# Result rows of two expert slots per token added up in DRAM by accumulating scatters, in the last stage of a mixture-of-experts encoder step

## Chip, cores and metric

The kernel runs on one core of one Trainium2 chip, as one launch. The metric is the device time of that core in microseconds (us). The time of the kernel before is the median of three runs.

## What is computed

One step of a one-layer encoder over 512 prompt frames and 32 sample frames (544 tokens of 1024 numbers, float32). A state-space branch and a pooling branch are mixed (not touched here), then comes a mixture of 32 experts, of which each token uses two:

```
combine = jnp.sum(jax.nn.one_hot(eidx, N_EXPERTS, dtype=jnp.float32) * wk[..., None], axis=1)
for e in range(N_EXPERTS):
    h = jax.nn.silu(xn @ w_gate[e]) * (xn @ w_up[e])
    y = y + combine[:, e:e + 1] * (h @ w_down[e]).astype(jnp.float32)
return x + y.reshape(b, l, dm).astype(x.dtype)
...
return _rmsnorm(x, g_final), ...
```

The output is the norm of x + y, times g_final.

## The kernel before

**Stages.** Up to about 290 us the mixers run (lines 1614 to 1749 on TensorE), then the output product and the router (L1809 to L1898), and from 370 us the expert stage. It works on one expert at a time. An expert has 64 slots of tokens; 544 tokens with two experts each over 32 experts are 34 used slots on average. Slots that are not used carry a row number past the end of the table, and the indirect DMAs drop them. One token row of 1024 numbers is handled as two half rows of 512, so a tile `rows[n]` is 128 half rows (64 slots, two halves) of 2 KB.

**Each expert.** GpSimd gathers the half rows of the expert's tokens from `x2_rows` in DRAM (`gather`, L687; the profile calls the tensor x_rows). TensorE transposes them (`turn_x`, L1916), multiplies by gate and up weights (`gate_up`, L1924), transposes the product (`turn_gate_up`, L1933) and multiplies by the down weights (`down`, L1941). VectorE adds the token row, so `rows[n]` then holds weight * y + the row that was gathered (`result`, L1547, which signals `y_ready`). GpSimd scatters this tile to DRAM (L703). `rows` has five buffers (`ROW_BUFS`), so the gather for expert e + 4 waits for the scatter of expert e - 1.

**Weights.** 2 MB each of gate, up and down weights of every expert stream in through SyncE's queue into a ring of 11 places (`load`, L495). Each load waits for the product that frees its place. Those of the last three experts are split into quarters (gate and up, L547) and halves (down, L551), in the same queue order.

**Two tables.** `y_parts` in DRAM has 2 x 2048 rows. A token's first choice of expert writes its two half rows in the first part, its second choice in the second part. `row_no` numbers them. No row is written twice. Ten DMAs from GpSimd's queue write zeros there early (L617). The last expert (31) isn't scattered: its rows stay in `rows[1]` and are picked onto tokens by a product with a 0/1 matrix (`pick`, L2032).

**Last stage.** `y_all` says that GpSimd has issued all 31 scatters. SyncE then waits for the landing of all of them, and loads the rows back tile by tile in the order 4, 0, 1, 2, 3 (`END_ORDER`; tile 4 has the 32 sample rows, the others 128), both parts side by side, 2048 numbers a token (L568). GpSimd adds the two parts (L748, `pair_sum`). For tiles 4 and 0 (`SUMMED`) VectorE adds the picked rows of the last expert from PSUM (L1580); for tiles 1, 2, 3 TensorE adds the sum into PSUM by a product with the identity (`add`, L2024). Then follow for each tile the square sum and root on ScalarE (L950, L953), and on VectorE five small steps (L971, L1588, L976, L1590) and the scaling (L1592), and the store by SyncE (L573).

Of the kernel before, what the change touches and what calls it, by code (L numbers as in the profile page):

```python
# [15 lines left out]
ALU = mybir.AluOpType  # L16
ACT = mybir.ActivationFunctionType
F32 = mybir.dt.float32
# [3 lines left out]
P = 128  # L22
D = 1024
SEQ, DEC = 512, 32
NT = SEQ + DEC
TT = 5
ROWS = [128, 128, 128, 128, 32]
OUT_ORDER = (4, 0, 1, 2, 3)
END_ORDER = (4, 0, 1, 2, 3)
SUMMED = (4, 0)  # L30
PAIRED = (4, 0, 1, 2, 3)
END_BANK = (2, 4, 6, 0, 0)
# [11 lines left out]
F = 512  # L44
# [6 lines left out]
PART = 2048  # L51
SKIP = 16384 + 1536
ROW_BUFS = 5
# [100 lines left out]
def encoder_step(nc, a, out):  # L154
    ctx = ExitStack()
    with ctx:
# [3 lines left out]
        x2_rows = nc.dram_tensor("x2_rows", (2 * NT, F), F32).ap()  # L160
        y_parts = nc.dram_tensor("y_parts", (2 * PART, F), F32).ap()
        ov_rows = nc.dram_tensor("ov_rows", (NOV, 4), F32).ap()
# [3 lines left out]
        def sem(name):  # L166
            return ctx.enter_context(nc.semaphore(name))
# [58 lines left out]
        zeros = at(O_Z, D)  # L226
# [19 lines left out]
        rows = [at(o, F) for o in (O_XG, O_XG + F, O_YSB, O_YSB + F, O_GU + F)]  # L246
# [98 lines left out]
        y_back = [sem(f"y_back{i}") for i in range(TT)]  # L345
        parts_zeroed, token_no_ready, picks_ready = sem("y_parts_zeroed"), sem("token_no_ready"), sem("picks_ready")
        g_spread, g_ready = sem("g_final_spread"), sem("g_final_ready")
        pair_sum, picked, rows_summed = sem("pair_sum"), sem("last_rows_picked"), sem("rows_summed")
        sum_done, final_ready = sem("sum_done"), sem("final_ready")
# [72 lines left out]
        def _(sp):  # L422
# [141 lines left out]
            for n in range(ROW_BUFS):  # L564
                sp.wait_ge(y_stored[n], 16 * scatters(n))
            by_token = y_parts.rearrange("(k t h) n -> t k (h n)", k=2, h=2)
            for i in END_ORDER:
                sp.dma_start(y_end[i][:ROWS[i]].rearrange("p (k n) -> p k n", k=2),  # L568
                             by_token[i * P:i * P + ROWS[i]]).then_inc(y_back[i], 16)
# [9 lines left out]
        def _(pool):  # L579
# [32 lines left out]
            span = 9 * F  # L612
            for k in range(2):
                by_part = y_parts[k * PART:k * PART + 9 * P].rearrange("(p n) c -> p (n c)", p=P)
                for c in range(0, span, D):
                    w = min(D, span - c)
                    pool.dma_start(by_part[:, c:c + w], zeros[:, 0:w]).then_inc(parts_zeroed, 16)  # L617

# [15 lines left out]
            pool.wait_ge(rows_zeroed, 16)  # L634
            pool.wait_ge(parts_zeroed, 16 * 10)
            pool.wait_ge(h_ready_y, 2)
# [29 lines left out]
            for odd in range(2):  # L666
                for k in range(2):
# [4 lines left out]
                      allow_small_or_imprecise_dtypes=True)  # L672
            pool.iota(row_no, pattern=[[2 * P, TT], [PART, 2]], base=1, channel_multiplier=2,
                      allow_small_or_imprecise_dtypes=True)
# [21 lines left out]
            for e in range(NE - 1):  # L696
                n = e + ROW_BUFS - 1
                if e == NE - 2:
                    pool.wait_ge(gu_done, NE - 1)
                    pool.iota(token_no, pattern=[[1, NT]], base=0, channel_multiplier=0,  # L700
                              allow_small_or_imprecise_dtypes=True).then_inc(token_no_ready, 1)
                pool.wait_ge(y_ready, e + 1)
                pool.indirect_dma_start(  # L703
                    out=y_parts, out_offset=bass.IndirectOffsetOnAxis(ap=y_row[:, e:e + 1], axis=0),
                    in_=rows[e % ROW_BUFS], in_offset=None, bounds_check=2 * PART - 1,
                    oob_is_err=False).then_inc(y_stored[e % ROW_BUFS], 16)
                if ROW_BUFS <= n < NE:
                    pool.wait_ge(y_stored[n % ROW_BUFS], 16 * (n // ROW_BUFS))
                    gather(n)
# [15 lines left out]
            def more(i, n):  # L725
                for half in range(2):
# [9 lines left out]
                pool.indirect_dma_start(  # L736
                    out=y_parts, out_offset=bass.IndirectOffsetOnAxis(ap=ov_y_row, axis=0),
                    in_=rows[0], in_offset=None, bounds_check=2 * PART - 1, oob_is_err=False).then_inc(ov_y, 16)
                pool.wait_ge(ov_y, n * 16)
# [4 lines left out]
            pool.sem_inc(y_all, 1)  # L744
            for i in PAIRED:
                y_i = y_end[i][:ROWS[i]]
                pool.wait_ge(y_back[i], 16)
                pool.tensor_tensor(y_i[:, 0:D], y_i[:, 0:D], y_i[:, D:2 * D], ALU.add).then_inc(pair_sum, 1)  # L748

# [207 lines left out]
        def _(dve):  # L957
# [227 lines left out]
            k = 1  # L1185
# [389 lines left out]
            for n, i in enumerate(SUMMED):  # L1575
                r = ROWS[i]
                dve.wait_ge(pair_sum, n + 1)
                dve.wait_ge(picked, n + 1)
                y_i = y_end[i][:r, 0:D].rearrange("p (h n) -> p h n", h=2)
                dve.tensor_tensor(y_i, ps[:r, END_BANK[i]:END_BANK[i] + 2, :], y_i, ALU.add).then_inc(rows_summed, 1)  # L1580
# [16 lines left out]
        def _(pe):  # L1597
# [444 lines left out]
            for i in END_ORDER[len(SUMMED):]:  # L2042
                if i == 3:
                    pe.wait_ge(rows_summed, 1)
                pick(i)
            for i in END_ORDER[len(SUMMED):]:
                pe.wait_ge(pair_sum, PAIRED.index(i) + 1)
                add(i, y_end[i][:, 0:D]).then_inc(sum_done, 1)
# [28 lines left out]
```

## Time and profile before

| | |
|---|---|
| median of 3 runs | 858.08 us (857.83 to 858.25) |
| profiled execution, own time | 856.64 us |
| its span in the trace | 855.0 us |
| outside the span | 1.64 us |
| TensorE matmul busy | 771.2 us, 90% |
| VectorE, ScalarE, GpSimd busy | 315.8, 137.6, 163.5 us |
| granted TensorE clock, mean | 0.97 |
| DMA | 255.63 MB, of them 17.43 MB on GpSimd's queue (q0) |

The span is what the trace covers; the execution's own time is 1.64 us more. Busy times overlap, so that they don't add up to the span. L703 is line 703 of the kernel before. "x32" behind a row counts instructions; one float32 product in the program is two of them on TensorE.

### The profile page before, as it was taken

What the parts mean: (1) busy time and instruction counts of PE and PEld (TensorE: products, weight loads), DVE (VectorE), ACT (ScalarE), POOL (GpSimd) and SP (SyncE); (2) the same over time, 40 slices, a digit from 0 to 9 for tenths busy, and PEclk for the clock granted to TensorE, in tenths of its full rate; (3) what the DMA queues carried; (4) which work ended last, traced back from release to release, by engine and by line L of the source; (5) the groups of instructions that cost most, each with busy time, mean ns of one, the idle gap of its engine ahead of it and who ended that gap; (6) DMA issues with size and microseconds to landing.
All of it is one profiled execution on the core that took longest, in us unless ns stands there. A gap on an engine that the chain in (4) does not pass through costs nothing.

```text
span 855.0 us, 9619 instructions
## 1 busy us (share of the span) xinstructions
PE 771.2 (90%) x3716; PEld 425.0 (50%) x3717; DVE 315.8 (37%) x825; ACT 137.6 (16%) x275; POOL 163.5 (19%) x255
## 2 busy tenths in 40 slices
PE   4999999999999899989999979789788797799984
PEld 3888888787877455543333323233233232333321
DVE  4799869724475444561111111101101011011117
ACT  5110021222222243310001000000001000000013
POOL 5100018560133200020111110110101100101123
PEclk9999999999999999999999989899999899999998
DMA  8948033253500693589999999999999999999994
GB/s 279 315 156 140 7 112 69 88 217 112 197 1 0 240 422 133 207 299 416 423 420 420 424 420 420 426 418 422 424 419 425 421 419 424 420 421 415 412 361 194
DMA packets 59698, 255.63 MB, mean 299 GB/s; under 512 B 18068, under 2 KB 18920, under 8 KB 41220
## 3 DMA queue, kind: packets, MB, share of 16 engines
q1 hardware_dynamic: 51074, 237.04, 70.3%
q0 software_dynamic: 8160, 17.43, 5.6%
q10 hardware_dynamic: 418, 0.53, 0.3%
q8 instruction: 30, 0.49, 0.2%
q14 instruction: 16, 0.13, 0.0%
HBM read 243.70 MB, written 19.03 MB: 307 GB/s over the span
## 4 chain that ended last, share of the span: by engine, by line
PE 63%; DMA 28%; DVE 4%; issue 2%; ACT 1%; POOL 0%; SPq 0%; DVEq 0%; ACTq 0%; POOLq 0%
DMA arena<-in_w_exp_up 27%; PE ps L1924 16%; PE ps L1649 13%; PE ps L1712 11%; PE ps L1941 8%; PE ps L1809 6%; PE ps L1916 1%; DMA arena<-in_x_prompt 1%; PE ps L1749 1%; PE ps L1742 1%; PE ps L1933 1%; PE ps L1620 1%; PE ps L1831 1%; DVE arena L1311 1%; PE ps L1898 1%
## 5 line engine op out<-in xcount | busy, mean ns | idle before, releaser
L1924 PE MATMUL ps<-arena 128*64 128x512 f32 x1024 | 245.1, 634 | 48.6 <-DMA arena<-in_w_exp_up 47.9
L1924 PEld LDWEIGHTS ps<-arena 128*64 128x64 f32 x1024 | 83.4, 145 | 188.7 <-issue 187.4
L1509 DVE TENSOR_TENSOR arena<-ps,arena 128x512 f32<-128x512 f32 x32 | 22.1, 692 | 275.7 <-PE ps L1916 275.7
L1941 PE MATMUL ps<-arena 128*64 128x512 f32 x512 | 118.6, 606 | 3.0 <-DVE arena L1543 3.0
L1649 PE MATMUL ps<-arena 128*128 128x272 f32 x480 | 110.8, 393 | 0.0
L1712 PE MATMUL ps<-arena 128*128 128x272 f32 x448 | 105.7, 394 | 2.2 <-DVE arena L1320 1.3
L703 POOL DMA_INDIRECT y_parts<-arena x31 | 31.1, 1004 | 370.4 <-DVE arena L1547 370.4
L1649 PEld LDWEIGHTS ps<-arena 128*128 128x128 f32 x480 | 91.0, 190 | 18.6
L1712 PEld LDWEIGHTS ps<-arena 128*128 128x128 f32 x448 | 83.9, 190 | 22.7 <-DVE arena L1320 3.0
L967 DVE TENSOR_TENSOR arena<-arena 128x256 f32<-128x256 f32 (+11 forms) x202 | 72.2, 358 | 13.0 <-ACT arena L870 3.9
L911 ACT ACTIVATE arena<-ps,arena 128x512 f32<-128x512 f32 x32 | 22.0, 687 | 291.1 <-PE ps L1924 291.1
L1941 PEld LDWEIGHTS ps<-arena 128*64 128x64 f32 x512 | 34.3, 138 | 63.2 <-issue 56.1
L1547 DVE SCALAR_TENSOR_TENSOR arena<-ps,arena 128x512 f32<-128x512 f32 x32 | 24.0, 750 | 96.8 <-PE ps L1941 96.8
L1809 PE MATMUL ps<-arena 128*128 128x512 f32 x128 | 59.6, 603 | 0.0
L1311 DVE TENSOR_TENSOR arena<-arena 128x256 f32<-128x256 f32 (+1 forms) x48 | 32.9, 686 | 29.8 <-PE ps L1712 27.9
L687 POOL DMA_INDIRECT arena<-x_rows,arena x32 | 32.9, 1028 | 20.0 <-DVE arena L1501 10.6
L1809 PEld LDWEIGHTS ps<-arena 128*128 128x128 f32 x128 | 22.8, 190 | 21.7 <-issue 21.5
L916 ACT ACTIVATE arena<-ps 128x256 f32<-128x256 f32 x32 | 12.3, 384 | 126.9 <-PE ps L1933 126.9
L1933 PEld LDWEIGHTS ps<-arena 128*128 128x128 f32 x128 | 17.8, 208 | 26.3 <-issue 24.3
L1916 PEld LDWEIGHTS ps<-arena 128*128 128x128 f32 x128 | 17.8, 209 | 26.0 <-issue 25.1
L1320 DVE TENSOR_TENSOR arena<-ps,arena 128x272 f32<-128x272 f32 x36 | 15.1, 437 | 26.1 <-PE ps L1712 25.9
L1933 PE MATMUL ps<-arena 128*128 128x128 f32 x128 | 23.9, 309 | 1.0 <-ACT arena L911 1.0
(242 smaller groups left out, 572.3 us busy)
## 6 DMA issues: line engine op xcount, KB each, us to landing
arena<-in_w_exp_gate SPq DMA_DIRECT2D x28, 2048.0 KB, 36.4
arena<-in_w_exp_up SPq DMA_DIRECT2D x27, 2048.0 KB, 33.3
arena<-in_w_exp_down SPq DMA_DIRECT2D x27, 2048.0 KB, 37.7
arena<-in_w_in SPq DMA_DIRECT2D x6, 2048.0 KB, 9.3
arena<-in_w_exp_up SPq DMA_DIRECT2D x20, 512.0 KB, 19.0
arena<-in_w_exp_gate SPq DMA_DIRECT2D x16, 512.0 KB, 16.9
arena<-in_w_exp_down SPq DMA_DIRECT2D x6, 1024.0 KB, 19.0
arena<-in_x_prompt SPq DMA_DIRECT2D x8, 512.0 KB, 9.2
```

The lines of the kernel that those rows point to most:

```text
L687: pool.indirect_dma_start(out=rows[e % ROW_BUFS], out_offset=None, in_=x2_rows, in_offset=bass.IndirectOffsetOnAxis(ap=x_row[:, e:e + 1], ...
L703: pool.indirect_dma_start(out=y_parts, out_offset=bass.IndirectOffsetOnAxis(ap=y_row[:, e:e + 1], axis=0), in_=rows[e % ROW_BUFS], in_offs ...
L967: step(dve.tensor_tensor(out_, x0, x1, op))
L1311: dve.tensor_tensor(dst, x0, x1, op).then_inc(w_sums, 1)
L1547: dve.scalar_tensor_tensor(out=rows[buf], in0=ps[:, 6 + par, :], scalar=scale, in1=rows[buf], op0=ALU.mult, op1=ALU.add).then_inc(y_ready, 1)
L1649: last = pe.matmul(dst[:, hh, 0:HALF], w[:, k, m * P:(m + 1) * P], rhs[:, k, hh * HALF:(hh + 1) * HALF], start=(k == 0), stop=(k == kk - 1))
L1712: last = pe.matmul(dst[:, 0:HALF], w_part[:, k, :], x_part[:, k, :], start=not onto and k == 0, stop=k == kh - 1, skip_group_check=onto)
L1809: last = pe.matmul(ps[:, 2 * (n % 2) + half, :], m_t[:, k, i * P:(i + 1) * P], (w0, w1)[half][:, k, :], start=(k == 0), stop=(k == 7))
L1916: last = pe.transpose(ps[:, bank, k * P:(k + 1) * P], blocks[:, k, :], ident)
L1924: last = pe.matmul(ps[n * TILE:(n + 1) * TILE, 2 + par, :], x_t[:, k, :], w[:, k, :], start=(k == 0), stop=(k == KD - 1))
L1933: last = pe.transpose(ps[:, 4 + par, k * P:(k + 1) * P], blocks[:, k, :], ident)
L1941: last = pe.matmul(ps[half * TILE:(half + 1) * TILE, 6 + par, :], h[par][:, k, :], w_down[:, k, half * F:(half + 1) * F], start=(k == 0), ...
```

## The change

The two parts of `y_parts` become one table, `y_rows`, with one row for each half token. Both choices of a token now have the same row number, and the scatter adds to what is there (`compute_op=ALU.add`). Since two scatters can touch the same row, each scatter first waits for the landing of the one before. Five DMAs of zeros are left of ten, the reload brings 1024 numbers per token, and GpSimd's five sums are gone. VectorE and TensorE wait for the reload itself. On TensorE, pick and add of tiles 1, 2 and 3 now alternate.

```diff
-PAIRED = (4, 0, 1, 2, 3)
...
-        y_parts = nc.dram_tensor("y_parts", (2 * PART, F), F32).ap()
+        y_rows = nc.dram_tensor("y_rows", (PART, F), F32).ap()
...
-            by_token = y_parts.rearrange("(k t h) n -> t k (h n)", k=2, h=2)
+            by_token = y_rows.rearrange("(t h) n -> t (h n)", h=2)
             for i in END_ORDER:
-                sp.dma_start(y_end[i][:ROWS[i]].rearrange("p (k n) -> p k n", k=2),
+                sp.dma_start(y_end[i][:ROWS[i], 0:D],
                              by_token[i * P:i * P + ROWS[i]]).then_inc(y_back[i], 16)
...
-            for k in range(2):
-                by_part = y_parts[k * PART:k * PART + 9 * P].rearrange("(p n) c -> p (n c)", p=P)
-                for c in range(0, span, D):
-                    w = min(D, span - c)
-                    pool.dma_start(by_part[:, c:c + w], zeros[:, 0:w]).then_inc(parts_zeroed, 16)
+            by_part = y_rows[0:9 * P].rearrange("(p n) c -> p (n c)", p=P)
+            for c in range(0, span, D):
+                w = min(D, span - c)
+                pool.dma_start(by_part[:, c:c + w], zeros[:, 0:w]).then_inc(sums_zeroed, 16)
...
-            pool.iota(row_no, pattern=[[2 * P, TT], [PART, 2]], base=1, channel_multiplier=2,
+            pool.iota(row_no, pattern=[[2 * P, TT], [0, 2]], base=1, channel_multiplier=2,
...
                 pool.wait_ge(y_ready, e + 1)
+                if e:
+                    pool.wait_ge(y_stored[(e - 1) % ROW_BUFS], 16 * ((e - 1) // ROW_BUFS + 1))
                 pool.indirect_dma_start(
-                    out=y_parts, out_offset=bass.IndirectOffsetOnAxis(ap=y_row[:, e:e + 1], axis=0),
-                    in_=rows[e % ROW_BUFS], in_offset=None, bounds_check=2 * PART - 1,
-                    oob_is_err=False).then_inc(y_stored[e % ROW_BUFS], 16)
+                    out=y_rows, out_offset=bass.IndirectOffsetOnAxis(ap=y_row[:, e:e + 1], axis=0),
+                    in_=rows[e % ROW_BUFS], in_offset=None, bounds_check=PART - 1,
+                    oob_is_err=False, compute_op=ALU.add).then_inc(y_stored[e % ROW_BUFS], 16)
...
-            for i in PAIRED:
-                y_i = y_end[i][:ROWS[i]]
-                pool.wait_ge(y_back[i], 16)
-                pool.tensor_tensor(y_i[:, 0:D], y_i[:, 0:D], y_i[:, D:2 * D], ALU.add).then_inc(pair_sum, 1)
...
-                dve.wait_ge(pair_sum, n + 1)
+                dve.wait_ge(y_back[i], 16)
                 dve.wait_ge(picked, n + 1)
...
                 pick(i)
-            for i in END_ORDER[len(SUMMED):]:
-                pe.wait_ge(pair_sum, PAIRED.index(i) + 1)
+                pe.wait_ge(y_back[i], 16)
                 add(i, y_end[i][:, 0:D]).then_inc(sum_done, 1)
```

GpSimd at the start of the expert stage. L703 is the scatter, L687 (after: L685) the gather; names in brackets are the semaphores waited for. Before:

```order
86 L687 DMA arena<-x_rows,arena 128x512 [waits rows_ready,x2_stored]
87 L687 DMA arena<-x_rows,arena 128x512 x4
88 L703 DMA y_parts<-arena 4096x512 [waits y_ready] x2
89 L687 DMA arena<-x_rows,arena 128x512 [waits y_stored0]
90 L703 DMA y_parts<-arena 4096x512 [waits y_ready]
91 L687 DMA arena<-x_rows,arena 128x512 [waits y_stored1]
```

The same place after the change:

```order
84 L685 DMA arena<-x_rows,arena 128x512 [waits rows_ready,x2_stored]
85 L685 DMA arena<-x_rows,arena 128x512 x4
86 L703 DMA y_rows<-arena 2048x512 [waits y_ready]
87 L703 DMA y_rows<-arena 2048x512 [waits y_stored0,y_ready]
88 L685 DMA arena<-x_rows,arena 128x512 [waits y_stored0]
89 L703 DMA y_rows<-arena 2048x512 [waits y_stored1,y_ready]
90 L685 DMA arena<-x_rows,arena 128x512 [waits y_stored1]
```

The wait for the scatter before (y_stored) has moved from the gather to the scatter ahead of it; the order of the DMAs is the same.

TensorE at the very end of the program: L2032 (after: L2028) is `pick`, L2024 (after: L2020) is `add`. Before:

```order
700 L2032 MATMUL ps<-arena 32x512 [waits picks_ready,g_final_ready,y_ready,y_all]
701 L2032 MATMUL ps<-arena 32x512
702 L2032 MATMUL ps<-arena 128x512 x6
703 L2032 MATMUL ps<-arena 128x512 [waits rows_summed]
704 L2032 MATMUL ps<-arena 128x512
705 L2024 MATMUL ps<-arena 128x512 [waits pair_sum]
706 L2024 MATMUL ps<-arena 128x512
707 L2024 MATMUL ps<-arena 128x512 [waits pair_sum]
```

After:

```order
700 L2028 MATMUL ps<-arena 32x512 [waits picks_ready,g_final_ready,y_ready,y_all]
701 L2028 MATMUL ps<-arena 32x512
702 L2028 MATMUL ps<-arena 128x512 x4
703 L2020 MATMUL ps<-arena 128x512 [waits y_back1]
704 L2020 MATMUL ps<-arena 128x512
705 L2028 MATMUL ps<-arena 128x512 x2
706 L2020 MATMUL ps<-arena 128x512 [waits y_back2]
707 L2020 MATMUL ps<-arena 128x512
708 L2028 MATMUL ps<-arena 128x512 [waits rows_summed]
709 L2028 MATMUL ps<-arena 128x512
710 L2020 MATMUL ps<-arena 128x512 [waits y_back3]
```

The adds stand between the picks instead of behind them, and wait for the reload and not for GpSimd's sum.

## Rows read from the trace of the kernel before

**Rows 1.** The page: busy tenths of TensorE and DMA, 40 slices of the span.

```profile
PE   4999999999999899989999979789788797799984
DMA  8948033253500693589999999999999999999994
```

**Rows 2.** The chain that ended last, from 750 us: start us, us, what.

```profile
739.05 35.33 DMA arena<-in_w_exp_up
...
838.08 2.19 DVE arena L976
...
850.66 1.28 DVE arena L1592
```

**Rows 3.** Waits, the first from 0 to 130 us, the second over the span, the third 774 to 833 us.

```profile
PE ps L1614 <- DVE arena L1016: 11.8, 3, 8.6
...
PE ps L1924 <- DMA arena<-in_w_exp_up: 47.9, 19, 4.1
...
PE ps L1924 <- DMA arena<-in_w_exp_up: 1.8, 1, 1.8
```

**Rows 4.** DMA from 400 to 774 us: packets, MB, share of 16 engines.

```profile
DMA packets 20668, 157.75 MB, mean 422 GB/s; under 512 B 3320, under 2 KB 3320, under 8 KB 5349
...
q0 software_dynamic: 4080, 6.99, 5.0%
```

**Rows 5.** All scatters with their landings, then scatters and gathers, 400 to 774 us.

```profile
L703 POOL DMA_INDIRECT y_parts<-arena x31: 982/1002/1040, 397.0 to 818.6; - x31
...
DMA to landing us min/median/max: 6.5/6.8/9.6
...
L703 POOL DMA_INDIRECT y_parts<-arena x26: 997/1002/1013, 408.9 to 773.6; - x26
...
L687 POOL DMA_INDIRECT arena<-x_rows,arena x25: 1026/1027/1038, 410.2 to 759.1; - x25
```

**Rows 6.** Timeline of GpSimd from 700 us: start, us, what, idle before.

```profile
799.40 1.00 POOL L703 DMA_INDIRECT y_parts<-arena  x1 [9.62 <-DVE arena L1547]
804.72 0.98 POOL L703 DMA_INDIRECT y_parts<-arena  x1 [4.33 <-DVE arena L1547]
...
818.64 0.99 POOL L703 DMA_INDIRECT y_parts<-arena  x1 [7.96 <-DVE arena L1547]
...
837.90 4.84 POOL L748 TENSOR_TENSOR arena<-arena 128x1024 f32<-128x1024 f32 x2 [0.21 <-DMA arena<-y_parts]
```

**Rows 7.** Timeline of VectorE from 833 us.

```profile
835.07 2.35 DVE L1580 TENSOR_TENSOR arena<-ps,arena 32x1024 f32<-32x1024 f32 x2 [1.26 <-PE ps L2032]
...
840.48 3.34 DVE L1592 SCALAR_TENSOR_TENSOR arena<-arena 32x1024 f32<-32x1024 f32 x1
843.75 0.13 DVE L971 TENSOR_SCALAR arena<-arena 128x1 f32<-128x1 f32 x1
...
844.12 0.22 DVE L976 SCALAR_TENSOR_TENSOR arena<-arena 128x1 f32<-128x1 f32 x1
...
845.77 0.15 DVE L971 TENSOR_SCALAR arena<-arena 128x1 f32<-128x1 f32 x1
```

**Rows 8.** Timeline of the adds of tiles 1 and 2, and ScalarE for tile 3.

```profile
838.53 3.77 PE L2024 MATMUL ps<-arena 128*128 128x512 f32 x8
...
844.82 1.02 ACT L950 ACTIVATE arena<-ps 128x1024 f32<-128x1024 f32 x1 [1.05 <-PE ps L2024]
...
845.97 0.29 ACT L953 ACTIVATE arena<-arena 128x1 f32<-128x1 f32 x1
```

**Rows 9.** Reload of the result rows, then last down pieces: us from issue to landing.

```profile
DMA to landing us min/median/max: 4.0/9.0/13.0
...
DMA to landing us min/median/max: 18.6/19.1/19.5
```

**Rows 10.** Issues by SyncE and the product that waits for them, timeline.

```profile
806.68 4.50 SPq L551 DMA_DIRECT2D arena<-in_w_exp_down  x2
827.66 5.35 PE L1941 MATMUL ps<-arena 128*64 128x512 f32 x16 [0.99 <-DVE arena L1543]
```

More of the change, by code:

```diff
@@ L345, in encoder_step @@
         y_back = [sem(f"y_back{i}") for i in range(TT)]
-        parts_zeroed, token_no_ready, picks_ready = sem("y_parts_zeroed"), sem("token_no_ready"), sem("picks_ready")
+        sums_zeroed, token_no_ready, picks_ready = sem("y_rows_zeroed"), sem("token_no_ready"), sem("picks_ready")
         g_spread, g_ready = sem("g_final_spread"), sem("g_final_ready")
-        pair_sum, picked, rows_summed = sem("pair_sum"), sem("last_rows_picked"), sem("rows_summed")
+        picked, rows_summed = sem("last_rows_picked"), sem("rows_summed")
         sum_done, final_ready = sem("sum_done"), sem("final_ready")
@@ L634, in _ @@
             pool.wait_ge(rows_zeroed, 16)
-            pool.wait_ge(parts_zeroed, 16 * 10)
+            pool.wait_ge(sums_zeroed, 16 * 5)
             pool.wait_ge(h_ready_y, 2)
@@ L736, in more @@
                 pool.indirect_dma_start(
-                    out=y_parts, out_offset=bass.IndirectOffsetOnAxis(ap=ov_y_row, axis=0),
-                    in_=rows[0], in_offset=None, bounds_check=2 * PART - 1, oob_is_err=False).then_inc(ov_y, 16)
+                    out=y_rows, out_offset=bass.IndirectOffsetOnAxis(ap=ov_y_row, axis=0),
+                    in_=rows[0], in_offset=None, bounds_check=PART - 1, oob_is_err=False, compute_op=ALU.add).then_inc(ov_y, 16)
                 pool.wait_ge(ov_y, n * 16)
```

## Prediction

> **What bounds the kernel now.** I read the 40 slices of the page first, then the chain of waits, TensorE's own waits, the DMA queues of the expert stage, and last the timelines of the last 30 us.
>
> In the slices [rows 1] the reader sees that the DMA engines stand at 9 without a break from about 385 us (slice 19) to the last slice but one, while TensorE dips to 7 and 8 between 500 and 780 us. The chain [rows 2] names the reason: a stretch of up weights (739.05 to 774.4 us) is the last link that is a transfer; behind it TensorE's products follow one another up to 833 us, and then VectorE's small steps (L976, L1592) to 851.94 us. TensorE waits for expert weights 19 times, 47.9 us in all, and of these only once, for 1.8 us, after 774 us [rows 3]. So there are three parts:
>
> 1. up to some 400 us the end is set by products; a transfer is not what is late there. The largest early wait of TensorE, 11.8 us, is for VectorE [rows 3];
> 2. from 400 to 774 us the 16 DMA engines set the time. They move 422 GB/s [rows 4], and the load that ends at 774.4 us has everything ahead of it that was put on these engines. TensorE catches up each time and waits. Any DMA work added here comes out at the end in full, any removed too;
> 3. from 774 us TensorE runs at its own pace to 833 us, and then the last stage takes 22 us, with VectorE as its last engine.
>
> **What each part of the change does.**
>
> *Zeros.* Five DMAs fewer, in the first part: 1152 rows of 2 KB, 2.36 MB. At the 422 GB/s of [rows 4] that is 5.6 us of DMA time. I take 0: the early wait is for VectorE, and TensorE never waits for a transfer in part 1. No cover is needed, since work is only taken away.
>
> *The scatters read.* This is the large unknown. An addition in DRAM must fetch the old row, add, and write it back. The trace has no such transfer. What it has is the price of a plain one. GpSimd's queue q0 took 5.0% of 16 engines over 374 us [rows 4], that is 18.7 us, and in this window it carried 26 scatters and 25 gathers [rows 5] and nothing else of weight (6.99 MB / 51 = 0.137 MB, which is 34 used slots x 4 KB). So one indirect transfer costs 18.7 / 51 = 0.367 us of all engines, whichever way it goes. A scatter that also has to fetch the rows is nearest to one scatter plus one gather of the same rows: 0.367 us more. Lower bound: 0, if the engine's fetching of old rows overlaps its writes altogether. Upper bound: four times the plain price, as if each row were handled as three further passes, +1.10 us; that is a bound by choice and not by a row, since nothing in the trace says how fast the adder is.
>
> How many count? 31 scatters are issued from 397.0 to 818.6 us [rows 5]. That at 397.0 runs while the engines are already full; in the window there are 26, of which that at 773.6 is too late to delay the load that lands at 774.4. So 26 count: 26 x 0.367 = **+9.5 us** (bounds 0 and 26 x 1.10 = 28.6).
>
> The later four (issued from 773.6 to 804.72) add 4 x 0.367 = 1.5 us ahead of the last weights. Of these, the first down half is issued at 806.68 and lands 18.6 us later, at 825.3 [rows 9, 10]; its product starts at 827.66 [rows 10]. It has 2.4 us to spare, so I take 0; without that cover it would cost up to 1.5 us.
>
> Here a page speaks against the change. The Trainium skill (Collectives: The Full Stack, "Why ReduceScatter is half of AllGather") says that an add in the DMA path isn't slow by the adding, but by its second source read, which goes in the same read ring and halves the rate. By it a scatter's engine time doubles, and the sum has the +9.5 us; by the mean rate of [rows 4] alone, counting bytes written, nothing would be added. No row of before shows an adding transfer, so only the run can decide.
>
> *The added wait.* Each scatter now waits for the landing of the one before. Behind it in GpSimd's queue stands the gather for expert e + 4, which already waited for the same landing, and whose rows are wanted four experts later. So only the scatter itself can be late. Landing takes 6.5 to 9.6 us [rows 5]; between 408.9 and 773.6 us the scatters are (773.6 - 408.9) / 25 = 14.6 us apart. In steady state the wait is over before it begins. The one tight place is 799.40 to 804.72, 5.3 us apart [rows 6]: the scatter of expert 29 will be issued at 799.40 + 6.5 = 805.9 or later. With landing time L, the last one (818.64) is delayed only if 799.40 + 2L > 818.64, L > 9.6. I take 0.
>
> *Reload.* SyncE waits for all landings: 818.64 + 6.8 = 825.4. Half the bytes come back. The first reload lands after 4.0 us [rows 9], at 829.4, and VectorE wants it at 835.07 [rows 7]; an adding scatter that lands up to 5.6 us later is still hidden. The others are wanted by TensorE later still. The halved reload thus gains nothing by itself.
>
> *GpSimd's sums.* The last two run from 837.90 to 842.74 us [rows 6]. In this time two VectorE steps of tile 4 are long: L976 takes 2.19 us [rows 2] and 0.22 for tile 0; L1592 takes 3.34 us, from 840.48 on [rows 7], though it has 32 rows of 1024, and for 128 rows the same line takes 1.28 [rows 2]. The first ends with one sum: 838.08 + 2.19 = 840.27, and the middle of the double row is 837.90 + 4.84 / 2 = 840.3. The second ends at 843.8, some 1.1 us after the last sum, about its own length. So the sums hold VectorE up, which is the last engine. Without them, from the start of L976 to the next tile's first step takes what it takes for tile 0: 845.77 - 844.12 = 1.65 us, in place of 843.75 - 838.08 = 5.67 us. **-4.0 us.**
>
> Does VectorE keep that? The other tiles take 845.77 - 843.75 = 2.02 us each, so their first steps come at 839.7, 841.8, 843.8 and 845.8. The adds of tiles 1 and 2 took 3.77 us from 838.53 [rows 8], behind all picks; now pick and add alternate and wait for no sum, so tile 1 is done about 2 us sooner, and the last add ends near 844 us. ScalarE's square and root take 845.97 + 0.29 - 844.82 = 1.44 us [rows 8], so tile 3 is ready at about 845.5. VectorE stays the last engine by 0.3 us, so it keeps the whole 4.0 us, or a few tenths less.
>
> The Trainium skill (SBUF — State Buffer, "Who interferes with whom") says that a VectorE instruction with two SBUF inputs contends with a GpSimd one that reads SBUF, and that one with a single SBUF input doesn't. By that rule L1580, with PSUM and one SBUF input, must be untouched, and the gain is limited to L976 and L1592; had all VectorE work been stretched, L1580 would give some more. The trace agrees: two L1580 take 2.35 us, 1.2 each [rows 7], as long as L1592 takes for a whole tile.
>
> **The sum.** Against the profiled execution: 856.64 + 9.5 - 4.0 = 862.1. The median of the runs stands 1.44 us above it, so 858.08 + 5.5 = **863.6 us**. A change of 0.2% (1.7 us) is about what can be told from none.
>
> **The ways it can go.**
>
> - *The fetch costs a second transfer* (the forecast): 863.6; own range 860 to 868, for +0.22 to +0.53 us a scatter. For it: fetch and scatter move the same rows on the same full engines. Chance 0.44.
> - *The fetch is free* (the other side): the engines overlap fetching with writing, part 2 stays as it is, and only the 4.0 us of the last stage remain: 854.1. It decides below (4.0 - 1.7) / 26 = 0.09 us a scatter. Against it: gathers, which fetch from DRAM, cost engine time like everything else. Chance 0.24.
> - *In between*, 0.09 to 0.22 us a scatter: 856.4 to 859.8, no change that can be told. Chance 0.10.
> - *The addition is dear*: the adder or small pieces hold the engine longer than a second pass. At the upper bound 858.08 - 4.0 + 28.6 = 882.7. For it: there are 68 rows of only 2 KB in each. Chance 0.14.
> - *The new wait sets the end*: adding scatters land late. The scatters of experts 28, 29 and 30 then run one behind the other from 799.40 us; the last lands at 799.40 + 3L, the first reload 4.0 later. That is past VectorE's 835.07 for L > 10.6. At L = 12: 835.4 + 4.0 = 839.4, +4.3 us, and the total is 863.6 + 4.3 = 867.9. For it: landings here already wait behind weights for up to 9.6 us. Against: the steady state would need L > 14.6. Chance 0.08.
>
> That the change doesn't do what it says, with VectorE's long steps having another cause, would give 867.6. The ends of the sums fit VectorE's steps so well that it gets no chance of its own beside the dear case.
>
> **Chances.** Slower: 0.44 + 0.14 + 0.08 = 0.66; same: 0.10; faster: 0.24. The range reaches down to the free fetch, 854, and up into the dear case, 880 (+1.0 us a scatter), leaving out some 0.1 in all above and the lowest few hundredths.
>
> **What the profile after would show.** q0 in the expert stage: 7.5% of the engines rather than 5.0% if a fetch doubles a scatter, 5.0% if it is free, over 12% at the upper bound. TensorE's wait for up weights grows from 47.9 us by some 9. Scatters' landing times: below 10 us if the wait is harmless; GpSimd's idle time then still ends with L1547. In the last stage, L976 at 0.22 and L1592 at 1.28 us or less for tile 4, and some 18 us in place of 22 from the last product to the end. **Wrong** would be: a scatter's price far from 0.73 us; a TensorE clock that falls at another time than before, which changes what products on the path take, the last down product (5.35 us, [rows 10]) for one; last weights that come later than their product.

## The result

The changed kernel takes 862.35 us (median of 20 runs, 860.12 to 864.83) against 858.57 us for the kernel before in its 20 runs beside it: a ratio of 1.0035, with a 95% interval of 1.0024 to 1.0045. That is 3.0 us slower by the ratio and 3.8 us by the medians. The forecast was 5.5 us slower. The direction was right; one term of the sum was too large by half and another a little too large.

The profiled execution of the changed kernel has a span of 861.0 us, 6.0 more than the 855.0 of before. Here are its slices, for TensorE and the DMA engines, to be laid beside [rows 1]:

```profile
PE   4999999999999899989999988788788798798986
DMA  8648033262500692589999999999999999999984
```

Nothing changed in kind. The DMA engines are full from slice 19 on, and TensorE still dips in the second half. DMA's second slice, 6 and not 9 tenths, is the missing half of the zeros; nothing waited for it.

The chain of waits from 735 us, which answers to [rows 2]:

```profile
748.11 34.18 DMA arena<-in_w_exp_up
782.28 0.14 issue
782.42 8.78 PE ps L1920 x32
...
842.62 0.90 issue
843.51 2.97 PE ps L2028 x12
846.48 1.91 PE ps L2020 x4
848.40 1.06 PE ps L2028 x4
849.46 1.91 PE ps L2020 x4
851.37 1.06 PE ps L2028 x4
852.43 1.93 PE ps L2020 x4
854.36 0.02 issue
854.38 1.12 ACT arena L946 x2
...
856.58 1.28 DVE arena L1588
```

The up weights that ended at 774.4 us in [rows 2] now end at 782.28. In the last stage TensorE's picks and adds (L2028, L2020) stand in the chain, where VectorE's steps of tile 4 stood before. Those steps are short now (L972 and L1588 are L976 and L1592 of before, which took 2.19 [rows 2] and 3.34 us [rows 7]):

```profile
847.68 0.21 DVE L972 SCALAR_TENSOR_TENSOR arena<-arena 32x1 f32<-32x1 f32 x1
...
848.11 1.27 DVE L1588 SCALAR_TENSOR_TENSOR arena<-arena 32x1024 f32<-32x1024 f32 x1
```

TensorE's wait for up weights over the span, to be read with [rows 3]; the columns are us in total, times, longest:

```profile
PE ps L1920 <- DMA arena<-in_w_exp_up: 52.5, 19, 4.0
```

DMA queues between 400 and 774 us, to be read with [rows 4]; the columns are packets, MB and share of 16 engines:

```profile
DMA packets 22080, 154.96 MB, mean 414 GB/s; under 512 B 4180, under 2 KB 4180, under 8 KB 7095
...
q1 hardware_dynamic: 16400, 147.88, 93.9%
q0 software_dynamic: 5667, 6.88, 7.7%
```

GpSimd's queue moves no more bytes by this count (6.88 MB against 6.99), but holds 7.7% of the engines in place of 5.0%, and in the same 374 us 2.8 MB less is moved in all. The MB don't show any fetched rows. What grew with the share is the number of packets, 5667 against 4080.

The scatters, to be read with [rows 5]:

```profile
L703 POOL DMA_INDIRECT y_rows<-arena x31: 1554/1583/1639, 398.8 to 829.9; - x31
...
  DMA y_rows<-arena: 8.6, 1
...
DMA to landing us min/median/max: 6.8/8.8/10.9
```

A scatter now takes GpSimd 1.58 us to issue (1.00 before), lands after 8.8 us in the median (6.8 before), and one of them waited 8.6 us for the landing of the one ahead. It is that of expert 29, as the timeline shows [rows 6]:

```profile
808.99 1.58 POOL L703 DMA_INDIRECT y_rows<-arena  x1 [9.01 <-DVE arena L1543]
819.21 1.55 POOL L703 DMA_INDIRECT y_rows<-arena  x1 [8.64 <-DMA y_rows<-arena]
...
829.93 1.55 POOL L703 DMA_INDIRECT y_rows<-arena  x1 [8.53 <-DVE arena L1543]
```

The last scatter, at 829.93, was again released by VectorE's result and not by a landing, so the wait didn't hold it up.

**Where the 6.0 us of the span come from.** I cut each profile at four points that are the same work in every kernel: the first gate and up product of expert 0, that of expert 28 (the last one that waits for weights), the end of the last down product, and the end of the span. The cuts of the two kernels, from their TensorE timelines, first before:

```profile
375.40 7.09 PE L1924 MATMUL ps<-arena 128*64 128x512 f32 x32 [0.71 <-issue]
...
774.51 7.09 PE L1924 MATMUL ps<-arena 128*64 128x512 f32 x32 [1.84 <-DMA arena<-in_w_exp_up]
```

and after:

```profile
377.16 7.09 PE L1920 MATMUL ps<-arena 128*64 128x512 f32 x32 [0.71 <-DVE arena L1505]
...
782.42 8.78 PE L1920 MATMUL ps<-arena 128*64 128x512 f32 x32 [3.73 <-DMA arena<-in_w_exp_up]
...
838.96 3.65 PE L1937 MATMUL ps<-arena 128*64 128x512 f32 x16 [0.99 <-DVE arena L1539]
```

| stretch | before | after | difference |
|---|---|---|---|
| start to product of expert 0 | 375.40 | 377.16 | +1.8 |
| full stage, expert 0 to 28 | 399.11 | 405.26 | **+6.15** |
| last products, to the last down product's end | 58.50 | 60.19 | +1.7 |
| last stage | 21.99 | 18.39 | **-3.60** |
| span | 855.0 | 861.0 | +6.0 |

The bold ones are the change. Of the other two, +1.7 is one more product that ran in part at the lower of TensorE's two clocks (1.2 and not 2.4 GHz). Before, this stretch had one, the last down product: 5.35 us [rows 10], where the same 16 matmuls take 3.65 us after the change. The changed kernel has two. The 32 matmuls from 782.42, after a wait of 3.73 us for weights, took 8.78 us and not 7.09, at a mean granted clock of 0.81, and a down product took 5.35 us. The +1.8 is mostly the same thing in the output product, long before any scatter: there eight matmuls took 5.31 us, at a mean granted clock of 0.69, where they took 3.70 before.

```profile
291.30 5.31 PE L1805 MATMUL ps<-arena 128*128 128x512 f32 x8
...
823.01 5.35 PE L1937 MATMUL ps<-arena 128*64 128x512 f32 x16 [0.99 <-DVE arena L1539]
```

Such a fall of the granted clock costs 1.6 to 1.7 us each time, and kernels with plain scatters have them too. The kernel of experiment 7 below has the one in the output product:

```profile
291.73 5.40 PE L1819 MATMUL ps<-arena 128*128 128x512 f32 x8
```

Its last products take 60.04 us and those of experiment 4 60.08, both with plain scatters; those of experiment 8, with adding ones, take 56.80. So I don't count these falls to the change. With one trace of each kernel it isn't shown that adding scatters never bring one more. Without them the change is 6.15 - 3.60 = +2.6 us, close to the 3.0 of the ratio.

### The profile page after: what moved, and what is told of

It is laid out like the page before. It is cut to its first block, busy times and chain, and to the rows that moved or that the text cites. A ratio compares the mean times of both kernels' runs of the same rounds, so it can differ in the third digit from the quotient of the medians.

```text
span 861.0 us, 9639 instructions
## 1 busy us (share of the span) xinstructions
PE 777.2 (90%) x3716; PEld 426.7 (50%) x3717; DVE 311.9 (36%) x825; ACT 137.4 (16%) x275; POOL 168.0 (20%) x245
## 4 chain that ended last, share of the span: by engine, by line
PE 66%; DMA 28%; DVE 2%; issue 1%; ACT 1%; POOL 0%; SPq 0%; DVEq 0%; ACTq 0%; POOLq 0%
DMA arena<-in_w_exp_up 27%; PE ps L1920 16%; PE ps L1645 13%; PE ps L1708 12%; PE ps L1937 8%; PE ps L1805 7%; PE ps L1912 1%; PE ps L1745 1%; PE ps L1738 1%; PE ps L1929 1%; PE ps L1616 1%; DMA arena<-in_x_prompt 1%; PE ps L1827 1%; PE ps L1610 1%; PE ps L2020 1%
## 5 line engine op out<-in xcount | busy, mean ns | idle before, releaser
L1920 PE MATMUL ps<-arena 128*64 128x512 f32 x1024 | 248.4, 641 | 53.2 <-DMA arena<-in_w_exp_up 52.5
L703 POOL DMA_INDIRECT y_rows<-arena x31 | 49.1, 1583 | 365.7 <-DVE arena L1543 330.1
L685 POOL DMA_INDIRECT arena<-x_rows,arena x32 | 33.9, 1058 | 20.0 <-DVE arena L1497 10.6
L1912 PEld LDWEIGHTS ps<-arena 128*128 128x128 f32 x128 | 17.8, 209 | 25.7 <-issue 25.2
```

The source lines that it names most:

```text
L685: pool.indirect_dma_start(out=rows[e % ROW_BUFS], out_offset=None, in_=x2_rows, in_offset=bass.IndirectOffsetOnAxis(ap=x_row[:, e:e + 1], ...
L703: pool.indirect_dma_start(out=y_rows, out_offset=bass.IndirectOffsetOnAxis(ap=y_row[:, e:e + 1], axis=0), in_=rows[e % ROW_BUFS], in_offse ...
L1912: last = pe.transpose(ps[:, bank, k * P:(k + 1) * P], blocks[:, k, :], ident)
L1920: last = pe.matmul(ps[n * TILE:(n + 1) * TILE, 2 + par, :], x_t[:, k, :], w[:, k, :], start=(k == 0), stop=(k == KD - 1))
```

## Experiments

Each was timed in five rounds beside the kernel before. The table has all, with the same cuts; the ratio is to the kernel before, with its 95% interval.

| kernel | ratio | full stage | last stage | q0 share |
|---|---|---|---|---|
| before | 1 | 399.11 | 21.99 | 5.0% |
| after | 1.0035 (1.0024 to 1.0045) | 405.26 | 18.39 | 7.7% |
| one table, plain scatters | 0.9964 (0.9948 to 0.9981) | 399.33 | 18.34 | 5.0% |
| two tables, adding scatters | 1.0097 (1.0078 to 1.0117) | 405.43 | 23.03 | 7.8% |
| wait alone | 1.0003 (0.9986 to 1.0019) | 398.46 | 22.13 | 5.0% |
| no sums | 0.9967 (0.9956 to 0.9978) | 399.19 | 18.14 | 5.0% |
| second plain scatter | 1.0133 (1.0109 to 1.0158) | 408.56 | 23.95 | 7.3% |
| half of the scatters adding | 1.0064 (1.0039 to 1.0089) | 402.31 | 22.70 | 6.4% |
| adding reload | 1.0017 (1.0 to 1.0033) | 399.23 | 22.83 | 5.0% |
| after, picks first | 1.0065 (1.0042 to 1.0087) | 405.67 | 18.16 | 7.7% |
| both parts of tile 3 on TensorE | 0.9973 (0.996 to 0.9985) | 398.74 | 19.54 | 5.0% |

**1. One table, plain scatters.** Is it the adding or the rest?

```diff
 # changed kernel
-                    oob_is_err=False, compute_op=ALU.add).then_inc(y_stored[e % ROW_BUFS], 16)
+                    oob_is_err=False).then_inc(y_stored[e % ROW_BUFS], 16)
```

> The changed kernel with plain scatters in place of adding ones: one table, the added wait, no sums, half the zeros and half the reload all stay. It leaves out the sum of a token's two choices, since the second scatter overwrites the first. Theory A (the fetch of the old rows costs DMA engine time in the full stage, all the rest of the change only gains): GpSimd's queue falls back from 7.7% to about 5.0% of the engines between 400 and 774 us, and the time is that of before less the last stage's gain of 3.6 to 4.0 us, 854.5 to 855 us. Theory B (the one table or the wait costs, not the adding): it stays near 862 us.

Measured: 855.12 us against 859.38, ratio 0.9964. The full stage is back at 399.33 us and the queue at its 5.0%:

```profile
q1 hardware_dynamic: 16667, 150.53, 96.2%
q0 software_dynamic: 4080, 6.99, 5.0%
```

Theory A holds, theory B is out: one word in the scatter is the whole loss, and everything else of the change gains 3.1 us.

**2. Two tables, adding scatters.** The opposite part alone; the added-to rows are zeros there, so that the output stays what it was.

```diff
 # kernel before
-                    oob_is_err=False).then_inc(y_stored[e % ROW_BUFS], 16)
+                    oob_is_err=False, compute_op=ALU.add).then_inc(y_stored[e % ROW_BUFS], 16)
```

> The kernel before, with only the scatters turned into adding ones; both tables, all zeros, GpSimd's sums and the full reload stay, and no wait is added. Theory A: the fetch is paid in full: queue share 7.7% between 400 and 774 us, and 6 to 7 us more than before, 864.5 to 865.5 us. If every us of engine share came out at the end it would be +9.5 us, 868. Theory B: no change, 858.5 us.

Measured: 866.66 us, 1.0097, which is 8.3 us and above the 6 to 7 I expected. The full stage has just the +6.3 of the changed kernel (405.43). The rest is in the two last stretches: one clock fall (+1.7), and a last stage of 23.03 us, 1.0 more than before: the scatters land later, the full reload starts later, and GpSimd's sums run on beside tile 0's steps:

```profile
848.41 5.62 POOL L748 TENSOR_TENSOR arena<-arena 128x1024 f32<-128x1024 f32 x2 [0.20 <-DMA arena<-y_parts]
848.44 3.38 DVE L1592 SCALAR_TENSOR_TENSOR arena<-arena 32x1024 f32<-32x1024 f32 x1
...
852.12 1.92 DVE L976 SCALAR_TENSOR_TENSOR arena<-arena 128x1 f32<-128x1 f32 x1
```

Now tile 0's L976 is held up too (1.92 us, where [rows 7] have 0.22). In the changed kernel there are no sums for a late reload to push back.

**3. The wait alone.**

```diff
 # kernel before
                 pool.wait_ge(y_ready, e + 1)
+                if e:
+                    pool.wait_ge(y_stored[(e - 1) % ROW_BUFS], 16 * ((e - 1) // ROW_BUFS + 1))
```

> The kernel before with only the added wait ahead of each scatter for the landing of the one before. Theory A: within 0.5 us of before, since scatters are 14.6 us apart and land in 7 to 10 us; only the scatter of expert 29 is issued later, by some 1.5 us, and nothing waits for it. Theory B (the wait has a part in the loss): 1 to 4 us more.

Measured: 1.0003 (0.9986 to 1.0019). The wait costs nothing that can be measured. Here the scatters are plain and land after 7.0 us in the median. With adding ones the full stage is as long without the wait (405.43, experiment 2) as with it (405.26).

**4. No sums.** The last stage alone, with both parts still loaded back.

```diff
 # kernel before
-            for i in PAIRED:
-                y_i = y_end[i][:ROWS[i]]
-                pool.wait_ge(y_back[i], 16)
-                pool.tensor_tensor(y_i[:, 0:D], y_i[:, 0:D], y_i[:, D:2 * D], ALU.add).then_inc(pair_sum, 1)
...
-                dve.wait_ge(pair_sum, n + 1)
+                dve.wait_ge(y_back[i], 16)
...
-                pe.wait_ge(pair_sum, PAIRED.index(i) + 1)
+                pe.wait_ge(y_back[i], 16)
```

> The kernel before without GpSimd's five sums; VectorE and TensorE wait for the reload itself. It leaves out the second choice of each token, but still loads both parts back. Theory A (the sums hold VectorE up by its L976 and L1592 steps of tile 4): those steps fall to 0.22 and 1.28 us, and the time is 3.5 to 4.0 us less, 854.5 to 855 us. Theory C (half of the last stage's gain comes from the halved reload): about 2 us less, 856.5 us.

Measured: 0.9967, 2.8 us less and not the 3.5 to 4.0 of theory A, though the last stage takes 18.14 us, 3.85 less than before (this profile has one clock fall more in its last products, which eats 1.6 of it in the span). With no work of GpSimd beside them, the two held steps are short:

```profile
840.43 0.21 DVE L972 SCALAR_TENSOR_TENSOR arena<-arena 32x1 f32<-32x1 f32 x1
840.67 0.15 DVE L1586 RECIPROCAL arena<-arena 32x1 f32<-32x1 f32 x1
840.86 1.27 DVE L1588 SCALAR_TENSOR_TENSOR arena<-arena 32x1024 f32<-32x1024 f32 x1
```

L972 and L1588 here are L976 and L1592 before: 0.21 and 1.27 us, against 2.19 [rows 2] and 3.34 [rows 7]. The reload was of full size, so theory C is out: the whole gain of the last stage comes from GpSimd's sums being gone. With the halved reload and the same order of picks and adds (experiment 8) the stage is as long, 18.16 us.

**5. A second plain scatter.** What does one more pass over a scatter's bytes cost, if nothing is fetched?

```diff
 # kernel before, behind the scatter of each expert; y_stored counts both
+                pool.indirect_dma_start(
+                    out=y_spare, out_offset=bass.IndirectOffsetOnAxis(ap=y_row[:, e:e + 1], axis=0),
+                    in_=rows[e % ROW_BUFS], in_offset=None, bounds_check=2 * PART - 1,
+                    oob_is_err=False).then_inc(y_stored[e % ROW_BUFS], 16)
```

> The kernel before with a second, plain scatter of the same rows to a spare table for every expert. It asks what a transfer of one scatter's bytes costs in the full stage when nothing is fetched. Theory A (an adding scatter is a plain one plus one more pass over the same bytes): queue share about 7.5 to 7.8% as with adding, and 7 to 8 us more, 866 us. Theory D (adding costs something of its own beyond the bytes): the second plain scatter costs clearly less than the 8 us of the adding one, 4 us or under.

Measured: 1.0133, +11 us, more than both theories said. The full stage is 408.56 us, +9.45, which is 0.36 us for each of 26; the rest is in the last stage, 2.0 us longer. That is the 0.367 us that the prediction read from [rows 4, 5] as the price of a plain transfer. But an adding scatter adds 6.15 / 26 = 0.24 us, two thirds of it. Theory D, that adding has a price of its own above the bytes, has it the wrong way round, and theory A isn't right to the letter either. The queue's row:

```profile
q1 hardware_dynamic: 16371, 147.08, 93.8%
q0 software_dynamic: 6011, 10.35, 7.3%
```

Here is the trap. This queue has 7.3% of the engines and costs 9.45 us; the adding one has 7.7% and costs 6.15. The weights' queue moves 147.08 MB here and 147.88 there in the same time. So the adding scatters take more time by the engines' record than they keep from the weights.

**6. Half of the scatters adding.**

```diff
 # kernel before
-                    oob_is_err=False).then_inc(y_stored[e % ROW_BUFS], 16)
+                    oob_is_err=False, **({} if e % 2 else {"compute_op": ALU.add})).then_inc(y_stored[e % ROW_BUFS], 16)
```

> The kernel before with adding scatters for the experts of even number alone, into the same two tables. Theory A: the cost goes by the number of adding scatters: 13 of the 26 that count, half of the 8 us, +4 us, 863 us; queue share 6.4%. If a first adding scatter switched something that costs once, it would be +8 us again.

Measured: 1.0064 (1.0039 to 1.0089), by the ratio 5.5 us and by medians 4.9; the interval takes in the 4 that I expected. The full stage is 402.31 us, +3.2, half of +6.3, and the share is 6.4%. The price goes by the number of adding scatters, 0.24 to 0.25 us each. In this profile the last stage is 0.7 us longer too.

**7. Adding outside the full stage.** A try at a better version: plain scatters, and for tiles 1, 2, 3 the second part is added in SBUF by three DMAs at the very end.

```diff
 # kernel before; SyncE loads the first part alone for i in ADDED = (1, 2, 3); PAIRED = (4, 0)
+            for i in ADDED:
+                pool.wait_ge(y_back[i], 16)
+                pool.dma_start(y_end[i][:ROWS[i], 0:D], by_token[i * P:i * P + ROWS[i], 1],
+                               accum_op=ALU.add).then_inc(xg_in[i], 16)
```

> Plain scatters into two tables as before. Of tiles 1, 2 and 3 SyncE reloads the first part alone, and three DMAs from GpSimd's queue add the second part to it in SBUF, after the full stage; GpSimd still sums tiles 4 and 0. Pick and add alternate on TensorE. Theory A: the adding is now outside the full stage, queue share 5.0%, and VectorE's L976 and L1592 of tile 4 are short, so 3 to 4 us less than before, 855.5 us. Rival (adding reloads are slow and late): each is issued only after GpSimd's second sum, and if they land over 4 us after their issue TensorE waits for them, and the gain is 0 to 2 us.

Measured: 1.0017, no gain. The full stage is that of before (399.23), but the last stage takes 22.83 us: the rival. The first adding reload is issued at 838.14, behind GpSimd's two sums, and TensorE gets its tile only at 843.64:

```profile
833.37 4.82 POOL L754 TENSOR_TENSOR arena<-arena 32x1024 f32<-32x1024 f32 x2 [8.06 <-DMA arena<-y_parts]
...
838.14 1.93 POOL L757 DMA_DIRECT2D arena<-y_parts  x2
...
843.64 2.55 PE L2034 MATMUL ps<-arena 128*128 128x512 f32 x4 [2.80 <-DMA arena<-y_parts]
```

An adding DMA of 512 KB thus took 5.5 us from issue to use, with no weights on the engines any more. They weren't idle: SyncE's plain reload of tile 3 landed only at about 841 us, and from 840 to 844 us the 16 engines were busy throughout. TensorE waited 2.8 us, its next products ran at a lower clock (0.62 granted from 844 to 848 us), and VectorE's steps for the tiles moved with it. How much of the loss is the late issue and how much the slow landing was not separated.

**8. The changed kernel with the old order of picks and adds.**

```diff
 # changed kernel
                 pick(i)
+            for i in END_ORDER[len(SUMMED):]:
                 pe.wait_ge(y_back[i], 16)
```

> The changed kernel with the old order on TensorE, all picks ahead of all adds. Theory A: with no sums to wait for, the adds end no later, and from the last product's end to the end of the span it takes 18.1 us in place of 18.4, so 0 to 0.3 us less than the changed kernel, 862 us. Rival: the alternating order gave part of the gain, and this is 1 us slower or more.

Measured: last stage 18.16 us against 18.39 in the changed kernel, 0.2 less as expected. The ratio, 1.0065 (1.0042 to 1.0087), is higher than the changed kernel's, and its interval overlaps that one narrowly. Its profile doesn't say why, as the profiled execution took 861.60 us and the median is 863.89. In it the product of expert 0 starts at 379.37 us, 4.0 later than before, through clock falls ahead of anything that this edit touches, and the last products take 1.7 us less than before. So the timing leaves open whether the order matters, and the last stage alone speaks for 0.2 us.

**9. The version that came out of it: both parts of tile 3 on TensorE.** Adding scatters cost more than all that they save, and the saving is in getting GpSimd's sums out of VectorE's way. TensorE has time to spare there, so it adds both parts of tile 3 itself, and GpSimd is done one sum sooner.

```diff
 # kernel before
-PAIRED = (4, 0, 1, 2, 3)
+PAIRED = (4, 0, 1, 2)
...
-                pe.wait_ge(pair_sum, PAIRED.index(i) + 1)
+                if i in PAIRED:
+                    pe.wait_ge(pair_sum, PAIRED.index(i) + 1)
+                else:
+                    pe.wait_ge(y_back[i], 16)
+                    add(i, y_end[i][:, D:2 * D], False)
                 add(i, y_end[i][:, 0:D]).then_inc(sum_done, 1)
```

> The kernel before with plain scatters and two tables; GpSimd sums the two parts of tiles 4, 0, 1 and 2 alone, and TensorE adds both parts of tile 3 into PSUM by two products with the identity. Theory A: GpSimd is done one sum (2.35 us) sooner, so VectorE's L1592 of tile 4 falls from 3.34 to 1.28 us while its L976 stays held up at about 2.2 us; TensorE has 1.9 us more to do, which it has time for. The last stage takes 20.0 us in place of 22.0, and the time is 2 us less than before, 857 us against 859. Rival: TensorE becomes the last engine and nothing is gained.

Measured: 856.64 us against 859.56, ratio 0.9973 (0.996 to 0.9985), faster than both kernels. The last stage takes 19.54 us, 2.45 less:

```profile
838.42 2.35 POOL L748 TENSOR_TENSOR arena<-arena 128x1024 f32<-128x1024 f32 x1 [0.19 <-DMA arena<-y_parts]
...
839.02 1.75 DVE L976 SCALAR_TENSOR_TENSOR arena<-arena 32x1 f32<-32x1 f32 x1
839.47 7.13 PE L2024 MATMUL ps<-arena 128*128 128x512 f32 x16
...
841.00 1.27 DVE L1592 SCALAR_TENSOR_TENSOR arena<-arena 32x1024 f32<-32x1024 f32 x1
```

L976 still waits for the last sum (838.42 + 2.35 = 840.77), L1592 no longer does. VectorE stays the last engine, with 16 matmuls of adds in place of 12 beside it.

## Why the prediction came out as it did

**The bound and its stretches: right.** The extra DMA work of the full stage came out at the end, with the stretch between expert 0 and expert 28 growing by 6.15 us, and no later stretch giving any of it back. TensorE's wait for up weights grew from 47.9 to 52.5 us, by 4.6 and not by some 9; the other 1.5 us of the stretch are TensorE's own products (352.5 us busy in it, 351.0 before).

**The price of the fetch: the step that was mis-sized.** "A scatter that also has to fetch the rows is nearest to one scatter plus one gather of the same rows: 0.367 us more", and so 26 x 0.367 = +9.5. Measured: 0.24 us, +6.15. The 0.367 itself was right, as the second plain scatter showed (0.36). What failed is the step from it to the adding scatter: the fetch was counted as a whole second transfer. The share of the queue even seemed to confirm it, 7.7% against 7.5% forecast; (7.7 - 5.0)% of 374 us is 10.1 us, and only 6.15 of them were lost. Over 374 us the record of the weights' queue shrank by 2.3%, 8.6 us, and the weights that it brought from 150.57 to 147.88 MB, by 1.8%, 6.7 us' worth. The two shares add up to 101.6%, but also to 101.2% before and 101.1% with the second plain scatter, so the small overlap in the records is no explanation by itself. Why an adding scatter costs a third less than a second plain one is open.

The rule of the Trainium skill (Collectives: The Full Stack, "Why ReduceScatter is half of AllGather"), that the second source read halves the rate, has the right sign here, but not the size: a scatter went from 0.36 to 0.60 us, by a factor of 1.65. Whether a second read is the cause, no run here shows. By the measurement the sum is +6.15, by the rule it was +9.5.

**The number of scatters that count: as far as the runs show, right.** Half of them adding gave half the cost, 3.2 us, which shows that the cost goes by their number. For the 26 itself there is the second plain scatter: 9.45 us at the 0.367 read from the trace before are 25.7 of them.

**The later four scatters at 0, the zeros at 0: right.** In the last products nothing but one clock fall differs, and TensorE's first part was as long as before apart from its own clock fall and 0.2 us. The reason given for the zeros is too short, though. The early wait for VectorE goes back to the load of the prompt, which is 8.74 us of the chain up to 11.08 us, so that a transfer is late there. But the zeros are issued only from 18.3 us on.

**The added wait at 0: right**, as experiment 3 shows. It bit in the place that was named, between experts 28 and 29, and there the scatter of expert 29 went out at 819.21 us, some 5 us after VectorE's result and not 1.2 as forecast (experiment 2, without the wait, issues it at 813.47), because the landing of the one ahead took 10.2 us and not 6.5. That is above the 9.6 at which the prediction has the last scatter held up as well. It was not: here it came 20.9 us after that of expert 28 and not 19.2, with the slowed down product at 823.01 between them. In the trace of experiment 8, 19.2 us apart and with a first landing of 10.1 us, it was not either, since the second landing was quicker. The longest landing, 10.9 us, is over the 10 that the prediction named as harmless, and was harmless too.

**GpSimd's sums: the mechanism right, the size a little too large.** L976 and L1592 fell to 0.21 and 1.27 us, as said. The last stage gained 3.60 us and not 4.0. The step that failed in part is "VectorE stays the last engine by 0.3 us": with pick and add alternating TensorE ends at 854.36 us and its tile 3 holds VectorE up for a moment. With the old order the stage is 0.2 us shorter.

The rule of the Trainium skill (SBUF — State Buffer, "Who interferes with whom") that a VectorE instruction with at most one SBUF input, outside the modes that use both ports, doesn't contend with GpSimd was borne out in experiment 4. L1580, with one input in PSUM, takes 2.34 us for two with no sum beside it, and 2.35 [rows 7] with a sum running from 835.34 us.

**The sum.** 858.57 + 9.5 - 4.0 would be 864.1; with the measured terms, 858.57 + 6.15 - 3.6 = 861.1, against 862.35 measured. The 1.2 us left are less than one clock fall, of which each execution may have its own number. That the forecast of 863.6 came within 1.3 us is thus partly luck: its two terms were 3.0 us too dear together, and these 1.2 us and the 0.5 us by which the kernel before ran slower beside it went the other way.

## What to carry to other kernels

An accumulating scatter wasn't free where DMA was the bound: with rows of 2 KB it cost a plain transfer plus two thirds of another. Compare that with what the removed sums cost *on the critical path*, not with their busy time. When a sum in a side engine hurts, look first at whom it holds up (here two VectorE steps behind GpSimd), and move as little as takes it out of the way: one tile's sum moved to TensorE gained 2.3 us by the ratio, where the adding scatters lost 3.0. And don't turn a queue's share of the engines into microseconds when the kind of packet changes; put the same number of packets in twice, plain, and compare the stretch.

## What the runs showed of the hardware

- An adding indirect scatter of 68 rows of 2 KB (the average) costs 0.24 us of a full DMA stage above a plain one, takes GpSimd 1.58 us to issue and not 1.00, and lands after 8.8 us in the median and not 6.8. A second plain scatter costs 0.36 us.
- With adding scatters the recorded time of a queue's packets grew by 10.1 us (5.0% to 7.7% of 374 us), while the stage grew by 6.15 us. With a second plain scatter it was 8.6 us (5.0% to 7.3%) for 9.45 us.
- An adding DMA of 512 KB from DRAM into SBUF, issued when no weights were left to load but plain reloads were still coming in, released its reader after 5.5 us.
- A VectorE step on one column that started beside a GpSimd sum ended with that sum: 2.19, 1.92 and 1.75 us in three kernels, for 0.22 us of work.
- A fall of the granted TensorE clock (a mean of 0.69 over eight matmuls, 0.81 over 32) costs 1.6 to 1.7 us where TensorE is the bound (3.70 to 5.31, 7.09 to 8.78 us), and comes in different places in the traces of kernels with the same TensorE work.
